# Decoder step on one core: in the second mixer's pair loop, the first two units of a pair take their projection fills in the place where all other units take them

## The diff under test

`early_fill` was true for units 0 and 1 of each pair of phase `b`. It did three things. It put the exponentials of the next unit (`ex`) and the fills of the unit ahead of the unit's first transposes (`tr`, `ev` of `gs[0]`). At unit 1 it also put the fill ahead of `flush()`, which holds what was left over from unit 0: the transposes of the second "o" half (`late`), and the products with the values of the last group. With the change `early_fill` is false everywhere, so that units 0 and 1 follow the order of all other units: `flush()` right after the next unit's scores, then the unit's first transposes and their copy, then the exponentials of the next unit and the fills.

```diff
@@ -209,7 +209,7 @@
         ending = [g["ends"] for g in gs if g["ends"]]
         here = slots.get((it, j), [])
         to_cmp = nxt is not None and nxt["b"] == "cmp"
-        early_fill = phase == "b" and j < 2
+        early_fill = False
         hold = nxt is not None and held(un, gs)
 
         if to_cmp:
```

## The computation

```python
def b_project(x, c, g, w_ada, b_ada, w_in):
    h = modulate(x, g, shift, scale)
    q, z, gl = jnp.split(h @ w_in, [HD, HD + N_BRANCH * HD], axis=-1)
    ...
def nsa_branches(q, qpos, ck, cv, gather_sel, wk, wv, wpos, table):
    logits = jnp.einsum('nqgrd,ncgd->ngrqc', q, ck).astype(jnp.float32) * ATTN_SCALE
    p_cmp = masked_softmax(logits, cvalid)
    o_cmp = jnp.einsum('ngrqc,ncgd->nqgrd', p_cmp.astype(cv.dtype), cv)
    ...
    p_sel = masked_softmax(logits, svalid[:, :, :, None, :])
    o_sel = jnp.einsum('ngqrl,ngqld->nqgrd', p_sel.astype(vs.dtype), vs)
    o_win = window_attend(q, qpos, wk, wv, wpos, WINDOW_B, table)
    return o_cmp, o_sel, o_win
def b_finish(x, o_cmp, o_sel, o_win, z, gl, gate, w_out):
    mix = jnp.sum(jax.nn.sigmoid(gl)[..., None] * ob * jax.nn.silu(z), axis=2)
    return x + gate * (mix.reshape(n, t, HD) @ w_out)
```

## The kernel as it stood

| | |
|---|---|
| measured time, median | 1626.4 us |
| the profiled execution: its own time / its span | 1625.92 us / 1623.9 us |
| TensorE matmul busy | 1545.4 us (95%) |
| TensorE weight load busy (beside the matmuls) | 1418.4 us (87%) |
| VectorE busy | 920.5 us (57%) |
| ScalarE busy | 614.7 us (38%) |
| GpSimd busy | 486.9 us (30%) |
| chain of work that ended last | TensorE 89%, VectorE 4%, ScalarE 2% |
| mean granted TensorE clock | 0.979 of full speed |

### Its profile

How to read it: one execution, slowest core, us unless ns; L and a number is a source line. 1 busy time by engine, 2 the same in 40 slices (tenths; PEclk the granted TensorE clock), 3 DMA queues, 4 the chain that set the end, 5 groups by cost and what they waited for, 6 DMA issues and landing times.

```text
span 1623.9 us, 31919 instructions
## 1 busy us (share of the span) xinstructions
PE 1545.4 (95%) x11930; PEld 1418.4 (87%) x11930; DVE 920.5 (57%) x2453; ACT 614.7 (38%) x1358; POOL 486.9 (30%) x294
## 2 busy tenths in 40 slices
PE   3999999998899999899999999999999999997997
PEld 1789899997899999799999999999999999986897
DVE  5634544555737244565755556555565565668465
ACT  4433333344117153224444344343443434444113
POOL 2221422224901533382121212212122121159570
PEclk8999999999999989899999999999999999999999
DMA  9333333333513255101120311201010010133832
GB/s 337 120 119 111 111 111 111 111 111 130 201 53 87 93 157 143 53 27 37 30 62 17 93 37 30 81 21 43 24 43 27 24 43 24 30 110 96 280 117 105
DMA packets 82738, 144.64 MB, mean 89 GB/s; under 512 B 19186, under 2 KB 54290, under 8 KB 82290
## 3 DMA queue, kind: packets, MB, share of 16 engines
q1 hardware_dynamic: 69354, 128.11, 24.2%
q10 hardware_dynamic: 10288, 8.46, 1.6%
q0 software_dynamic: 2944, 6.04, 1.3%
HBM read 128.44 MB, written 19.35 MB: 91 GB/s over the span
## 4 chain that ended last, share of the span: by engine, by line
PE 89%; DVE 4%; ACT 2%; SPq 2%; issue 2%; DMA 1%; POOL 0%; DVEq 0%; ACTq 0%
PE PS L1086 17%; PE PS L1088 16%; PE PS L1087 16%; PE PS L1372 10%; PE PS L1385 10%; PE PS L1352 5%; PE PS L1353 5%; PE PS L1517 2%; PE PS L1362 2%; PE PS L1314 1%; PE PS L1381 1%; PE PS L1334 1%; ACT PT L1756 1%; SPq L644 1%; PE PS L1321 1%
## 5 line engine op out<-in xcount | busy, mean ns | idle before, releaser
L1086 PE MATMUL PS<-HT_r,WR_r 128*128 128x344 f32 x1296 | 430.4, 332 | 2.5 <-POOL WR_r L712 2.0
L1087 PE MATMUL PS<-XT_r,WR_r 128*128 128x344 f32 x1296 | 415.6, 321 | 0.0
L1088 PE MATMUL PS<-HT_r,WR_r 128*128 128x344 f32 x1296 | 415.5, 321 | 0.0
L710 POOL TENSOR_TENSOR WR_r<-WR,ONE 128x1024 fp32r<-128x1024 f32 x58 | 115.5, 1991 | 932.1 <-DMA WR<-w_b 595.5
L1748 ACT ACTIVATE PB<-PB,NM 128x257 f32<-128x257 f32 (+9 forms) x384 | 248.8, 650 | 138.3 <-DVE NM L2164 138.1
L1086 PEld LDWEIGHTS PS<-HT_r,WR_r 128*128 128x128 f32 x1296 | 245.8, 190 | 4.8 <-issue 3.9
L1087 PEld LDWEIGHTS PS<-XT_r,WR_r 128*128 128x128 f32 x1296 | 245.8, 190 | 0.0
L1088 PEld LDWEIGHTS PS<-HT_r,WR_r 128*128 128x128 f32 x1296 | 245.4, 189 | 0.0
L2177 DVE COPY PT<-PS 128x256 f32<-128x256 f32 (+2 forms) x192 | 121.5, 633 | 203.0 <-PE PS L1372 202.9
L1372 PE MATMUL PS<-CST,PB 128*128 128x128 f32 (+1 forms) x1360 | 210.8, 281 | 5.0 <-ACT PT L1756 3.0
L1756 ACT ACTIVATE PT<-PS 128x512 f32<-128x512 f32 (+2 forms) x192 | 104.2, 543 | 286.3 <-PE PS L1372 286.2
(11 more groups left out here) (332 smaller groups left out, 2451.4 us busy)
## 6 DMA issues: line engine op xcount, KB each, us to landing
WR<-w_ada SPq DMA_DIRECT2D x64, 512.0 KB, 5.4
WR<-w_b SPq DMA_DIRECT2D x32, 512.0 KB, 3.3
WR<-w_a SPq DMA_DIRECT2D x16, 512.0 KB, 4.5
STR<-scratch SPq DMA_DIRECT2D x128, 48.0 KB, 1.9
XT<-x SPq DMA_DIRECT2D x8, 516.0 KB, 6.8
HT<-x SPq DMA_DIRECT2D x8, 516.0 KB, 7.6
HT<-x_mid SPq DMA_DIRECT2D x8, 516.0 KB, 5.2
STR<-scratch SPq DMA_DIRECT2D x128, 32.0 KB, 1.9
```

Of the source, the lines that this page charges most:

```text
L1086: pe.matmul(out, hw[:, k, :], high, start=(k == 0), stop=False)
L1087: pe.matmul(out, hw[:, k, :], low, start=False, stop=False)
L1088: return pe.matmul(out, lw[:, k, :], high, start=False, stop=(k == NC - 1))
```

## Timing with the edit

Change in run time: +2.8%.

The changed kernel took 1671.8 us (median of 4, 1665.3 to 1677.9) against 1626.2 us before: ratio 1.0285, 95% interval 1.0254 to 1.0316. Run again on another occasion beside the experiments, it took 1673.8 us against 1626.0 us, ratio 1.0297 (1.0266 to 1.0327). So it is slower by 46 to 48 us, where 23.5 were forecast and 1655 was the upper end of the range.

A forecast was written before the change was run, and what follows sets the result against it. The prediction took TensorE to bound the pair loop. Seven pairs at 1.4 + 1.35 - 0.24 us (17.6 us) and about 6 us for the first add 23.5 us to 1626.4: 1649.5 us, range 1643 to 1655.

The forecast's parts named there:

- TensorE bounds the loop, and the change only takes away cover: Pair loop: TensorE is busy 95% of the span; no work is added or removed, two hidden waits come to lie on it.
- First wait, 1.4 us in each pair and 5.0 us in the first: Unit 0: transposes of g0, now ahead of the fills, wait for the compressed exponential, about 1.4 us, first pair 5.0 us.
- Second wait, 1.35 us in each pair: Unit 1: transposes of o1, no longer behind a fill, wait for VectorE's tile, about 1.35 us in each pair.
- Given back: 0.24 us: Before the transposes of g1: the 0.24 us gap goes, since g0 is copied out during the fills.
- Together 23.5 us: Whole kernel: seven pairs at 1.4 + 1.35 - 0.24 make 17.6 us, the first pair about 6 us, together 23.5 us.
- Nothing later has idle time to take it up: Behind the waits: no later idle time absorbs the added 23.5 us, so 1626.4 becomes about 1650 us.

The follow-up runs named there:

- The wait for the exponential alone: Against the kernel before, only unit 0 of each pair takes the new order, unit 1 keeps its fill ahead: 1638.0 us, ratio 1.0079.
- the wait for the second gate tile alone: Against the kernel before, only unit 1 of each pair takes the new order, unit 0 keeps its fills ahead: 1649.1 us, ratio 1.0139.
- the two alone: Against the kernel before, new order at only unit 0 (1638.0 us) and, in another run, at only unit 1 (1649.1 us).

## Afterwards

### Why the prediction was wrong

The forecast was 1649.5 us, range 1643 to 1655, slower with a chance of 0.95. The direction and the mechanism of the waits were right; the size was half of what was measured.

- **"TensorE bounds the loop, and the change only takes away cover": right.** No instruction was added. VectorE's and ScalarE's busy times are those of before (920.5 and 923.3 us; 614.7 and 613.1 us).
- **"First wait, 1.4 us in each pair and 5.0 us in the first": right for the other pairs, and for the first in one trace of two.** Once the transposes of the compressed weights stand ahead of the two projection fills, they wait for the exponential: 1.45 us in six pairs, 5.09 us in the first. In a second trace of the changed kernel it is 2.77 us in the first pair, so the 5.0 us hold by luck; what is alike in both traces is the sum of the first pair's two waits, 6.8 and 6.1 us. The one exception is the fifth pair with 3.13 us; there one VectorE instruction of the softmax took 2.37 us in place of 0.69 us. Such a long one is in the trace before too (2.42 us at the most), where a fill covers it; in the second trace of the changed kernel there is none, and the fifth pair waits 1.45 us. The forecast took its rows at 902 to 914 us for the second pair's; they are the third's, which changes nothing, as pairs 2 to 7 are alike. With only unit 0 of each pair in the new order the kernel took 1638.0 us against 1626.0 us.
- **"Second wait, 1.35 us in each pair": right, a little short.** The forecast's own figures give 1.31 us (4.14 less 2.83). It is 1.48 to 1.49 us, 1.73 us in the first pair (3.30 us in the second trace), of which 0.14 us lie between the end of the gate tile and the start of the transposes. The wait is there since the fill that stood between the scores and the transposes of the second gate tile has gone.
- **"Given back: 0.24 us": right**; the gap before the last transposes of the compressed weights is gone in all pairs. The one pair of the changed kernel without any loss of clock is longer by 2.66 us, where 2.5 was forecast.
- **"Together 23.5 us": this is where it failed.** The sum priced a wait of TensorE at its own length and put the term behind it, the lower clock that follows, at nothing without giving a reason. In the fourth pair the granted clock falls from 1.00 to 0.50 (of the two levels, from 2.4 to 1.2 GHz) near the end of the second wait, and for about 6.8 us the matmuls take some 1.8 times as long (four transposes 1.09 us, before 0.60 us). This cost 3.0 us in a pair, more than either wait. In the changed kernel TensorE's busy time grew by 23.3 us for the same matmuls, beside 27 us of added idle time.
- **"Nothing later has idle time to take it up": right.** From the start of the last pair to the end, the change added another 4.9 us, where the fourth pair, with the same waits and as long at the low clock, added 5.7 us.

**The main cause, in two halves.** About 24 us are the waits themselves and about 24 us the low clock that follows the idleness. The run that shows it kept the changed order and filled the waits with 9 matmuls of no use at each place (31 at the first wait of the first pair): it took 1649.7 us, beside 1626.0 us of the kernel before and 1673.8 us of the changed kernel. Its pairs 1 to 7 were at clock 1.00 and pairs 2 to 7 were 106.3 us long, and in the second and third pair the transposes behind both waits start within 0.01 us of where they start in the changed kernel's, counted from the start of the pair. What is left in that run, 23.8 us, is what the forecast had counted. That it comes so near to 23.5 us is in part luck: pairs 2 to 7 are each 2.7 us longer (forecast 2.5), the first 7.6 us (forecast 6), and its four times spread over 12 us. That it was the new order, delaying VectorE, ScalarE or the DMA further on, is ruled out by the same run. The Trainium skill, page "TensorE: Matmul & The Clock Gate", section "What's actually happening", says that the engine's clock has two states which follow from its recent activity, the low one the default; the trace agrees, with 0.50 and 1.00 as the only levels that these stretches settle at. The same page's section "HAM oscillation — how this bites in real kernels" tells of a loop that loses its clock again in each iteration; that agrees for pairs 3 to 7 here, each of which is longer by more than its waits. The waits in the page's loop are of about 3 to 5 us; here two of 1.45 and 1.48 us, with work between them, were enough in five of the six pairs that have just these waits.

**What stays open.** Which wait brings the clock down isn't settled. The wait for the exponential alone left it at 1.00 in five of the pairs 2 to 7 (in the sixth it is 3.1 us long, and the clock fell), the wait for the second gate tile alone, 1.05 us long, lowered it in three of these six and not in the others, and both together lowered it in five of the six, pairs 3 to 7, in both traces of the changed kernel. Pairs with the same waits differ, and so do runs of one kernel: eight runs of the changed kernel spread over 12.6 us, following their mean clock of 0.960 to 0.968. The interaction, 12.6 us more for both parts than for the sum of the two alone, was measured, but its rule was not. In the profiled run with the waits filled, the last pair still shows a mean clock of 0.95, before 0.98; why isn't known.

### What to carry to other kernels

When TensorE bounds a loop and runs at the full clock, new waits of one to one and a half microseconds may cost twice their length, as they did here (47.8 us for some 24 us of waits): look in the trace for the granted clock in the microseconds behind such gaps, and put the risk into the range as a term of its own. Fills of independent matmuls do two jobs, they cover latency and they hold the clock; their place is right ahead of the transposes and products that need a result of another engine. To tell the two costs apart, fill the wait with matmuls of no use and keep the order: what goes is the clock, what stays is the wait.

### What the runs showed of the hardware

- Two waits of TensorE of 1.45 and 1.48 us, with 10.8 us of full work between them, were followed by about 6.8 us at half the clock in four of the eight pairs of the trace, by 3.4 us in one (pair 3) and by none in another (pair 2). With the first wait alone the clock stayed full in five of the pairs 2 to 7.
- Where the first wait was 2.8 or 3.1 us long, with no second one behind it, the clock fell for 3.4 us.
- 9 added matmuls (1.57 us) in a wait of 1.5 us cost nothing (a pair of 106.29 us, without them 106.27 us at full clock), and the clock stayed at 1.00 in the first seven pairs.
- The share of busy time hides this: the engine counts as busy for the whole of each slowed matmul. It shows in the busy total for the same number of matmuls (1545.4 and 1568.7 us), hardly in the share (95% and 94%).
